# Clamp of the attention's exponentials moved from GpSimd to VectorE

**Trace summary.** One profiled execution on the slowest core, in us unless ns is written; L12 is line 12 of the kernel. 1 busy time (PEld: TensorE's weight loads), 2 busy tenths in 40 slices (PEclk: granted clock), 3 DMA queues, 4 the chain that ended last, 5 costly groups with the idle time before them and its releaser, 6 DMA issues.

```text
span 3073.4 us, 36377 instructions; the slowest of 8 cores (3053.4 to 3073.4 us)
## 1 busy us (share of the span) xinstructions
PE 2185.3 (71%) x9296; PEld 872.6 (28%) x9296; DVE 1593.6 (52%) x2317; ACT 1734.8 (56%) x2561; POOL 688.3 (22%) x552
## 2 busy tenths in 40 slices
PE   2447576677768777777677967687776777778697
PEld 0213222232223322232233422233222232223233
DVE  1175754276543755524864475537653375553372
ACT  1143576437865278864366356753786537886351
POOL 0020332113322133310221032211332113332020
PEclk8758788888889889888898978898888888889798
DMA  9856345843446411222323521254112351113332
GB/s 156 161 89 156 99 115 144 161 182 83 125 111 161 152 42 56 75 84 94 133 83 126 183 83 69 83 167 168 55 64 92 112 192 42 55 49 104 142 120 94
DMA packets 54965, 342.90 MB, mean 112 GB/s; under 512 B 6640, under 2 KB 8048, under 8 KB 30832
## 3 DMA queue, kind: packets, MB, share of 16 engines
q1 hardware_dynamic: 52272, 291.29, 27.7%
q0 software_dynamic: 2496, 49.29, 10.3%
HBM read 352.08 MB, written 87.03 MB: 143 GB/s over the span
## 4 chain that ended last, share of the span: by engine, by line
PE 42%; ACT 16%; issue 13%; DVE 12%; DMA 9%; POOL 5%; SPq 1%; ACTq 1%; DVEq 1%; POOLq 0%
PE ps L813 11%; PE ps L824 9%; PE ps L719 5%; ACT pt L957 5%; POOL u L1254 5%; DVE gv L1204 4%; DVE gv L1200 4%; PE ps L801 3%; PE ps L770 3%; PE ps L688 3%; ACT u L941 3%; PE ps L774 3%; DMA wb<-s_in 2%; DMA xp<-x 2%; DMA xs<-xl 2%
## 5 line engine op out<-in xcount | busy, mean ns | idle before, releaser
L813 PE MATMUL ps<-h,wb 128*128 128x512 bf16 x2816 | 737.1, 416 | 143.1 <-DVEq L1213 131.6
L1254 POOL TENSOR_SCALAR u<-u 128x1024 f32<-128x1024 f32 (+2 forms) x320 | 426.5, 1333 | 1814.2 <-ACT u L941 1814.2
L1167 DVE TENSOR_TENSOR at<-u,pt 128x1024 bf16<-128x1024 f32 (+2 forms) x320 | 341.4, 1068 | 708.7 <-ACT pt L957 706.0
L813 PEld LDWEIGHTS ps<-h,wb 128*128 128x128 bf16 x2816 | 274.4, 104 | 550.6 <-issue 326.2
L949 ACT ACTIVATE lt<-u 128x1024 f16<-128x1024 f32 (+2 forms) x320 | 297.2, 929 | 236.1 <-POOL u L1254 235.1
L824 PE MATMUL ps<-actb,wb 128*128 128x512 bf16 x1408 | 354.3, 414 | 62.8 <-POOL actb L1263 60.6
L957 ACT ACTIVATE pt<-ps 128x1024 f32<-128x1024 f32 (+2 forms) x320 | 283.0, 884 | 147.2 <-PE ps L774 145.2
L1075 DVE SCALAR_TENSOR_TENSOR acc<-hc,pvec,acc 128x512 f32<-128x512 f32 x480 | 336.1, 766 | 0.0
L1263 POOL TENSOR_TENSOR actb<-gv 128x512 bf16<-128x512 f32 x176 | 233.0, 1340 | 401.4 <-ACT gv L985 262.6
L941 ACT ACTIVATE u<-ps 128x1024 f32<-128x1024 f32 (+2 forms) x320 | 285.0, 891 | 31.0 <-DVE at L1167 28.2
L1200 DVE SCALAR_TENSOR_TENSOR gv<-ps,pvec,gv 128x511 f32<-128x511 f32 x352 | 262.7, 746 | 70.7 <-ACT gv L978 52.8
(11 more groups left out here) (80 smaller groups left out, 1859.8 us busy)
## 6 DMA issues: line engine op xcount, KB each, us to landing
wb<-s_up SPq DMA_DIRECT2D x88, 1024.0 KB, 4.9
wb<-s_down SPq DMA_DIRECT2D x64, 704.0 KB, 4.8
wb<-s_in SPq DMA_DIRECT2D x40, 1024.0 KB, 6.4
s_up<-w_up POOLq DMA_DIRECT2D x22, 1024.0 KB, 9.9
xp<-xs SPq DMA_DIRECT2D x11, 2048.0 KB, 9.4
xp<-x SPq DMA_DIRECT2D x8, 2048.0 KB, 12.4
wb<-s_out SPq DMA_DIRECT2D x16, 1024.0 KB, 6.0
xs<-xp SPq DMA_DIRECT2D x7, 2048.0 KB, 7.1
```

Of the source, the lines that this page charges most:

```text
L813: ins = pe.matmul(bank(s.bank), lhsT=wv[:, k, c:c + 128], rhs=h[:, k, :], start=(k == 0), stop=(k == 7))
L1167: dve.tensor_tensor(out=at[t.n % NA][:, :, t.c0:512], in0=u[t.n % NU][:, :, t.c0:512], in1=pt[t.n % NP][:, :, t.c0:512], op=ALU.mult).then ...
L1254: pool.tensor_scalar(out=ap, in0=ap, scalar1=U_MAX, scalar2=0.0, op0=ALU.min, op1=ALU.max).then_inc(u_ok, 1)
```

**Old kernel.**

- time, median of 3 runs: 3089.34 us (3084.25 to 3134.19)
- the profiled execution: time, span of its slowest core: 3074.98 us, 3073.4 us
- PE / VectorE / ScalarE / GpSimd busy: 71% / 52% / 56% / 22%
- chain that ended last: PE / ACT / DVE / POOL: 42% / 16% / 12% / 5%
- product `at`, L1167, VectorE: x320, 341.4 us busy, mean 1068 ns
- taps, L1200 and L1204, VectorE: x352 each, mean 746 and 749 ns
- ScalarE L949 waiting for the clamp, L1254: 235.1 us, 161 times, longest 13.1 us
- VectorE L1167 waiting for ScalarE L957: 706.0 us, 261 times
- TensorE L774 waiting for ScalarE L949: 88.1 us, 8 times, longest 12.8 us
- TensorE L813 (up) waiting for a bank after the taps: 131.6 us, 79 times

**Computes.**

```python
z = jnp.einsum("bhqd,bhkd->bhqk", qb, kb).astype(jnp.float32) * scale
mask = s_pos < t_pos
log_1m_beta = jnp.where(mask, -jax.nn.softplus(z), 0.0)
log_beta = -jax.nn.softplus(-z)
log_a = log_beta + lax.cumsum(log_1m_beta, axis=3, reverse=True) - log_1m_beta
a = jnp.where(mask, jnp.exp(log_a), 0.0)
outs.append(jnp.einsum("bhqk,bhkd->bhqd", a.astype(vb.dtype), vb))
```

**Modification.** The clamp is issued by VectorE. In VectorE's order it takes the place that the plan gives it: ahead of the beat's product `a`, and behind all that was listed before.

```diff
@@ VectorE
+            def clamp(f):
+                t = f["t"]
+                dve.wait_ge(u_raw, t.n + 1)
+                ap = u[t.n % NU][:, :, t.c0:512]
+                dve.tensor_scalar(out=ap, in0=ap, scalar1=U_MAX, scalar2=0.0, op0=ALU.min,
+                                   op1=ALU.max).then_inc(u_ok, 1)
+
             def a(f):
...
-                  "a": a, "wout": wout, "hfix": hfix_row, "taps": taps, "down": down}
+                  "clamp": clamp, "a": a, "wout": wout, "hfix": hfix_row, "taps": taps, "down": down}
@@ GpSimd
-            def clamp(f):
-                t = f["t"]
-                pool.wait_ge(u_raw, t.n + 1)
-                ap = u[t.n % NU][:, :, t.c0:512]
-                pool.tensor_scalar(out=ap, in0=ap, scalar1=U_MAX, scalar2=0.0, op0=ALU.min,
-                                   op1=ALU.max).then_inc(u_ok, 1)
...
-            do = {"setup": setup, "cast": cast_step, "clamp": clamp, "mult": mult}
+            do = {"setup": setup, "cast": cast_step, "mult": mult}
```

**Outcome.** Slower: a run takes 6.5% more time than it did.

The change makes the kernel slower: ratio to before 1.065, 95% interval 1.0616 to 1.0685. Two runs took 3282.53 and 3284.66 us against 3077 to 3089 us; in the two others the cores of one die had a lower TensorE clock, and all ratios in this document leave such runs out. The profiled execution spans 3281.0 us against 3073.4 us, 207.6 us more.

A forecast was written before the change was run, and what follows sets the result against it. The prediction took attention beats to be bound by a ring through several engines, not by one engine. From 3089 us it summed - 70 + 40 - 12 to near 3050 us, range 2975 to 3135.

The forecast's parts named there:

- The clamp was forecast at 0.7 to 0.9 us on VectorE: Clamp moved to VectorE: 0.7 to 0.9 us expected, upper bound about 1.09 us from twice a half-width operation's 546 ns.
- The ring: Attention beats: engine chain between score exponentials, 4.29 us, GpSimd's part 1.4; claimed 0.4 to 0.6 us less where VectorE is free.
- VectorE needs about 0.8 + 1.2 + 1.7 = 3.7 us of 4.29, which just fits: Long-block beat with one up-projection tile: VectorE's total work claimed to fit within the beat, despite the multiply's later start.
- The sum of 228 long-block beats at -0.3 us, -70 us: Beats of the two longest block kinds: each claimed 0.3 us shorter, -70 us in all.
- The short blocks were to lose 40 us: Other 83 beats carrying an FFN: later taps hold back PSUM banks, 0.5 us more each, +40 us.
- At the block starts nothing was to come back: Each block's first clamp, 12.58 us on GpSimd: little regained, since VectorE is busy with convolution taps and norm products.
- the 12 us forecast for the first block: First block's start: no VectorE backlog there, so its first clamp's 12 us was claimed as gain.
- The strongest way to the other side: All 311 FFN beats: taps behind the delayed multiply stall TensorE 0.5 us, about 3240 us; slower by over 2% got 0.16.

**Why the prediction was wrong.**

The main cause of the slowdown is where the clamp stands in VectorE's in-order queue. It stands ahead of the beat's product and waits for the exponential of two tiles further on, so the product, and the FFN's taps behind it, wait for something that they do not need. In the changed kernel the product starts a median of 1.63 us after the end of the exponential that it needs; before, it was 0.10 us. With the same work on VectorE, but the clamp listed behind the product, the kernel took 1.0233 of its time before, where the change took 1.065: the place alone is worth 4.2 of the 6.5 per cent. VectorE's added work is the smaller part: a like amount of it, waiting for nothing, with the clamp left on GpSimd, cost 1.0129. A run that gave the product the wait, with the clamp left on GpSimd, took 1.0525, but it does not price the wait: there the product collided with GpSimd's clamp, which took 2.07 us in place of 1.16.

Point by point:

- The clamp was forecast at 0.7 to 0.9 us on VectorE. It takes 0.69 us (median). Right.
- The ring, the chain of steps through several engines that sets the length of a beat, was to become 0.4 to 0.6 us shorter where VectorE is free. (0.7 to 0.9 us in place of 1.16 gives 0.3 to 0.5.) Beats of 3.78 us stand in the trace, against 4.29 before. Right, but few beats are so free: those with one up tile and no silu went from a mean of 4.46 to 4.85 us.
- "VectorE needs about 0.8 + 1.2 + 1.7 = 3.7 us of 4.29, which just fits" is the step that failed: clamp, product and taps of a beat with one up tile were held against the length of the beat. (With the prediction's own 1.07 for the product and 1.50 for the taps the sum would be 3.4 us, which fits all the more.) The prediction had said that the product would wait for the next exponential, and then put that wait at nothing in such beats: it adds up work and leaves out when the work may start. VectorE waited 757 us at the clamp for u, and so the product began late by the 1.63 us above, 0.9 of it for the rest of the exponential and about 0.7 for the clamp. Two other in-order queues passed that on. TensorE stood at the product with v ahead of its next FFN tile: 186 us against 96; listing that product one beat later took back about 1.7 of the 6.5 per cent. And ScalarE stood at the silu, which waits for the taps, ahead of the next logarithm: 90.5 us against 36.3. Beats with a silu took 115 of the 178 us lost in the beats. The sum of 228 long-block beats at -0.3 us, -70 us, was in fact +138 us (the blocks of 48 and 64 beats; the forecast counts one closing step more in each).
- The short blocks were to lose 40 us, because late taps hold back PSUM banks. The three with an FFN lost 77 us. The direction was right, the size half. The mechanism shows in part: TensorE's waits for a bank after the taps grew by 30 us in these three (80.2 to 110.0 us). How much of the 77 us they account for was not isolated.
- At the block starts nothing was to come back, since VectorE is at convolution taps and norm products. Right: the longest wait of the logarithm was 13.1 us before and after. But the 12 us forecast for the first block did not exist: its first clamp took 0.39 us, the seven long clamps were those of blocks 2 to 8, and the first block took 97.3 us before and 98.3 us after.
- The strongest way to the other side, taps behind the delayed product stalling TensorE by 0.5 us in all 311 beats with an FFN, 3240 us, came nearest. The loss was 207.6 / 311 = 0.67 us a beat. But that path was only one of several: TensorE's waits for banks after the taps grew by 55.5 us (131.6 to 187.1), beside those for the product and ScalarE's for the taps. It was put down as the unlikely case because VectorE's busy time seemed to fit.

How much of the remaining 2.3 per cent with the clamp behind the product is VectorE's work (1.3 per cent when measured alone) and how much the later clamp was not separated. Nor was the share of TensorE's lower clock, 0.826 against 0.847 before and 0.836 with the clamp behind the product.

**What to carry to other kernels.**

An instruction moved to another engine takes its wait along, and on an in-order queue all behind it inherits that wait. Before summing busy times, ask for each neighbour what it waited for until now and what it will wait for, and follow that delay into the next queues. If the moved step needs a later input than its neighbour, list it behind the neighbour: here that one exchange was worth 4 of 6.5 per cent. And when a run adds a wait to test a cause, look in its trace at what else the wait brings together: here it made two engines start on the same data at once, and one of them took 0.91 us longer.

**What the runs showed of the hardware.**

GpSimd's clamp of 12.07 to 12.88 us at the start of blocks 2 to 8 was not slow work; the shortest clamp took 0.39 us. In all seven it ended 0.26 us after VectorE's unbroken run of operations with two SBUF inputs had ended. In the second block, the clamp ran to 693.84 and the last product of the norm ended at 693.58. Three other kernels with the clamp on GpSimd (the product made to wait, idle work on VectorE, the product with v one beat later) show the same at all 21 starts, with clamps of 9.72 to 13.10 us. So that clamp was held off by VectorE, and moving it to VectorE could not help: it now stands in the queue behind the same run. Timeline after, start of the second block (13.08 us of waiting again):

```profile
713.57 10.02 DVE L1075 SCALAR_TENSOR_TENSOR acc<-hc,pvec,acc 128x512 f32<-128x512 f32 x15
...
723.50 5.38 DVE L1025 SCALAR_TENSOR_TENSOR h<-xp,pvec,rs 128x512 bf16<-128x512 f32 x8
728.80 0.29 DVE L1166 TENSOR_SCALAR u<-u 128x256 f32<-128x256 f32 x1
729.19 0.42 ACT L949 ACTIVATE lt<-u 128x256 f16<-128x256 f32 x1 [13.08 <-DVE u L1166]
```

It works the other way as well. VectorE's clamp took 1.75 us in place of 0.69 where GpSimd's multiply was already running:

```profile
1198.35 1.41 POOL L1263 TENSOR_TENSOR actb<-gv 128x512 bf16<-128x512 f32 x1 [20.08 <-ACT gv L985]
1198.56 1.75 DVE L1166 TENSOR_SCALAR u<-u 128x1024 f32<-128x1024 f32 x1
```

It ended 0.55 us after the multiply. With another multiply running from 1174.81 to 1176.07, a VectorE operation on 4 columns took 0.92 us (1175.17 to 1176.09) in place of 0.17. And where the product on VectorE began 0.05 us ahead of GpSimd's clamp, in the kernel whose product was made to wait, the clamp took 2.07 us in place of 1.16 and ended 0.90 us after the product. The Trainium skill, "SBUF — State Buffer", section "Who interferes with whom", says that a VectorE instruction with two SBUF inputs, or one in a 2-port mode, and a GpSimd instruction that reads SBUF exclude each other for a whole instruction. These rows agree, and go further: GpSimd was kept out not for one instruction but for the rest of a run of 26, 17 or 18 of which began only after the clamp had. The reading rests on the times in the traces; no run tested it by itself.
